# Three gate projection tiles as fill in the attention in place of two

## The diff under test

`F2` becomes 3. The attention takes a third gate tile (the kernel's tile 2), and its pieces stand at steps 15, 16, 18, 19, ..., 60, 61: two in every three steps in place of one. The halves then end at steps 25, 37, 49 and 61 in place of 36 and 60. Tile 3, the first of the convolution, is now the odd one that is prepared in the attention, and lies beside tile 1 in the keys' region. Loads on SP stand at n = 20 and 40 in place of 32, casts on VectorE at n = 10, 30 and 50 in place of 10 and 48, and GpSimd makes a third low part, after all queries and keys have been turned. Everything behind is counted from F2: the delta rule keeps its 304 pieces, AFTER becomes 44, and 32 pieces are left beside the gating. The last two steps of `load_gating` would lie past the loop in `sp_4` and are issued behind it.

```diff
-        w3x = [rowsr[:, 1, :, P * i:P * i + P] for i in range(2)]
+        w3x = [rowsr[:, 1, :, P * i:P * i + P] for i in range(PAIRS)]
...
-        F2 = 2
+        F2 = 3
...
-            return tuple(w3x) if i == 1 else (w3hi[:, i % 2], w3lo[:, i % 2])
+            return (w3x[i - 1], w3x[i]) if i in (1, 3) else (w3hi[:, i % 2], w3lo[:, i % 2])
...
-        fill_at.update({15 + 3 * j: 1 for j in range(PIECES)})
+        fill_at.update({15 + 3 * j // 2: 1 for j in range(2 * PIECES)})
...
-                if n == 2 * PER:
-                    load_w3(sp, 2)
+                if n in (20, 40):
+                    load_w3(sp, 1 + n // 20)
...
-                if n in (10, 3 * PER):
-                    split_hi(dve, 1 if n == 10 else 2)
+                if n in (10, 30, 50):
+                    split_hi(dve, 1 + n // 20)
...
             split_lo(pool, 2)
+            pool.wait_ge(q_mm, 16)
+            split_lo(pool, 3)
...
+            for step in range(2 * NF - AFTER, ZT + 2):
+                load_gating(sp, step)
```

## What the kernel has to compute

```python
h = rms_norm(x, norm_g) * (1.0 + scale[:, None]) + shift[:, None]
p = h @ w_in
(sb_q, sb_k, sb_v, sb_z, dn_q, dn_k, dn_v, dn_z, dn_b, dn_a,
 merge_sb, merge_dn) = jnp.split(p, IN_SPLITS, axis=-1)
o_sb = from_heads(stick_breaking_attention(qa, ka, va)) * jax.nn.silu(sb_z)
o_dn = gated_delta_rule(qb, kb, vb, beta, log_decay)
o_dn = rms_norm(o_dn, dn_norm_g) * jax.nn.silu(z_dn)
y = (jax.nn.sigmoid(merge_sb) * (o_sb @ w_branch_sb)
     + jax.nn.sigmoid(merge_dn) * (o_dn @ w_branch_dn))
out = y @ w_out
return x + gate[:, None] * out
```

## The kernel as it stood

| | us |
|---|---|
| median of 3 runs | 1009.69 (1009.57 to 1011.82) |
| the profiled execution | 1010.35 |
| its span | 1008.5 |
| TensorE busy | 967.7 (96%) |
| VectorE busy | 527.7 (52%) |
| ScalarE busy | 321.8 (32%) |
| GpSimd busy | 192.6 (19%) |

### Profiler output for the unedited kernel

How to read it: one execution, slowest core, us unless ns; L and a number is a source line. 1 busy time by engine, 2 the same in 40 slices (tenths; PEclk the granted TensorE clock), 3 DMA queues, 4 the chain that set the end, 5 groups by cost and what they waited for, 6 DMA issues and landing times.

```text
span 1008.5 us, 14265 instructions
## 1 busy us (share of the span) xinstructions
PE 967.7 (96%) x5795; PEld 812.5 (81%) x5795; DVE 527.7 (52%) x764; ACT 321.8 (32%) x732; POOL 192.6 (19%) x96
## 2 busy tenths in 40 slices
PE   4999999999999899999999999999999989999998
PEld 3889999678777688888787788888888778788886
DVE  3776896688668345445323438023334466654422
ACT  6452111467766522121361111123222551110000
POOL 0001120150001011211222121200001015873000
PEclk9799999999999999999999999999999999999999
DMA  9851600611211121121222153611211675336231
GB/s 322 226 172 29 182 2 22 217 32 30 49 40 28 32 71 42 42 63 42 63 74 94 46 153 105 177 44 53 63 47 49 238 261 168 126 125 209 85 104 62
DMA packets 120587, 100.58 MB, mean 100 GB/s; under 512 B 18023, under 2 KB 100544, under 8 KB 120266
## 3 DMA queue, kind: packets, MB, share of 16 engines
q1 hardware_dynamic: 90218, 76.07, 25.0%
q10 hardware_dynamic: 30304, 23.60, 7.8%
HBM read 73.44 MB, written 24.12 MB: 97 GB/s over the span
## 4 chain that ended last, share of the span: by engine, by line
PE 78%; DVE 6%; DMA 5%; ACT 4%; POOL 3%; issue 2%; SPq 0%; ACTq 0%; DVEq 0%
PE psum L759 36%; PE psum L267 7%; PE psum L268 7%; PE psum L269 7%; DMA sg<-z_scratch 3%; PE psum L1005 3%; PE psum L990 2%; DVE stick L1100 2%; PE psum L976 2%; PE psum L1328 1%; PE psum L978 1%; ACT sg L1902 1%; POOL hlo L1931 1%; PE psum L382 1%; POOL sg L1940 1%
## 5 line engine op out<-in xcount | busy, mean ns | idle before, releaser
L759 PE MATMUL psum<-hhi,w3hl 128*128 128x512 f32 x1120 | 370.7, 401 | 4.0 <-SPq L253 2.2
L759 PEld LDWEIGHTS psum<-hhi,w3hl 128*128 128x128 f32 x1120 | 211.8, 189 | 49.8 <-issue 4.6
L759 PE MATMUL psum<-hlo,w3hl 128*128 128x512 f32 x560 | 219.3, 392 | 0.0
L748 POOL TENSOR_TENSOR w3hl<-w3raw,w3hl 128x1024 fp32r<-128x1024 f32 x43 | 104.6, 2433 | 521.5 <-DVE w3hl L741 521.5
L759 PEld LDWEIGHTS psum<-hlo,w3hl 128*128 128x128 f32 x560 | 106.1, 190 | 21.8 <-issue 1.9
L1100 DVE TENSOR_TENSOR_SCAN stick<-stick,zero 128x1024 f32<-128x1024 f32 (+7 forms) x64 | 95.3, 1524 | 31.3 <-ACT stick L1050 31.1
L267 PE MATMUL psum<-w1hi,hhi 128*128 128x256 f32 (+2 forms) x320 | 99.2, 310 | 0.0
L269 PE MATMUL psum<-w1hi,hlo 128*128 128x256 f32 (+2 forms) x320 | 98.1, 307 | 0.0
L268 PE MATMUL psum<-w1lo,hhi 128*128 128x256 f32 (+2 forms) x320 | 98.1, 306 | 0.0
L759 PE MATMUL psum<-ohi,w3hl 128*128 128x512 f32 x256 | 79.6, 390 | 4.0 <-issue 4.0
L741 DVE CAST w3hl<-w3raw 128x1024 fp32r<-128x1024 f32 x43 | 34.4, 799 | 72.0 <-DMA w3raw<-in_w_in 33.7
(11 more groups left out here) (221 smaller groups left out, 1428.1 us busy)
## 6 DMA issues: line engine op xcount, KB each, us to landing
z_scratch<-zst ACTq DMA_DIRECT2D x44, 256.0 KB, 2.2
w3raw<-in_w_in ACTq DMA_DIRECT2D x20, 512.0 KB, 4.2
ada<-in_ada_w SPq DMA_DIRECT2D x16, 512.0 KB, 5.7
w3raw<-in_w_in SPq DMA_DIRECT2D x16, 512.0 KB, 4.0
sg<-z_scratch SPq DMA_DIRECT2D x8, 1024.0 KB, 4.9
xrow<-in_x SPq DMA_DIRECT2D x4, 1024.0 KB, 6.1
w1raw<-in_w_in SPq DMA_DIRECT2D x4, 1024.0 KB, 8.4
adag<-in_ada_w SPq DMA_DIRECT2D x8, 512.0 KB, 4.4
```

The source lines that it names most:

```text
L748: nc.gpsimd.tensor_tensor(lo, w3raw[:], cast(hi), ALU.subtract).then_inc(w3_lo, 1)
L759: t = nc.tensor.matmul(out_, a[:, kt, :], moving[b][:, kt, 512 * half:512 * half + 512], start=(ends[0] and kt == k0 and m == 0), stop=(en ...
```

## Measured

Change in run time: +0.3%.

| | before | after |
|---|---|---|
| median of 15 runs each, us | 1010.29 | 1013.71 (1010.61 to 1016.67) |
| the profiled execution's span | 1008.5 | 1012.6 |
| TensorE busy | 967.7 | 969.2 |

One of the 15 executions before took 2244.74 us and stands outside the ratio; the others took 1008.80 to 1012.91. The ratio of the runs is 1.003 with a 95% interval of 1.0017 to 1.0042: the changed kernel is slower by some 3.0 us (1.7 to 4.2). The forecast was +3.5.

What follows compares the result with a forecast made beforehand. It took TensorE to bound the kernel nearly everywhere. Attention +7.2, gating -3.2, clock +1.6, branch waits -1.6 and the end -0.5 sum to +3.5 us on 1009.7, so 1013.2, range 1009.2 to 1017.4.

Steps and rivals of the forecast that it cites:

- what ends the stage beside the gating: Stage beside the gating: weights end it now; after the change 10.7 us of pieces' time becomes waiting for gated outputs.
- The attention, +7.2: Attention: 16 pieces cost 11.2 us, gaps take back 4.3, added copies cost 0.3; bounds +5.9 and +11.5.
- the second 0.89: Attention, step 41: TensorE's wait for VectorE's low parts, of which the piece at step 40 fills 0.70 us.
- the first 0.89: Attention, step 37: TensorE's wait for the output's copy on ScalarE, expected to go as halves end at odd steps.
- The 0.20 at step 25: Attention, step 25: TensorE's wait of 0.20 us for VectorE's low parts, expected to be filled by a new piece.
- The gating, -3.2: Beside the gating: its end stays at 824.2, earlier weights let TensorE start at 824.3 in place of 827.48.
- The clock, +1.6: Start of branch projections: low clock after the wait, sized by eight matmuls at 352.66; bounds 0 and 2.1 us.
- The start of the kernel, with its 0: Lower bound of the clock's loss: after 7.18 us of idleness at kernel start the clock showed 1.00.
- The waits behind it, -1.6 and -0.5: Branch projections lose weight waits of 0.22 and 1.42; output projection loses its 0.33 wait and the pipeline's refill.
- Rival (b): Branch projections: tile 1's weights come late behind both halves of output weights, 4.1 us more, 1017.3; chance 0.12.
- (a): Attention: all eight gaps fill and it grows by only 5.9; total 1010.3 to 1011.9, say 1011.1; chance 0.38.
- (c): Attention: the 16 pieces lie wholly in TensorE's waits on ScalarE and VectorE, only -3.7 is left, 1006.0; chance 0.07.

Runs made afterwards that it cites:

- Experiment 4: The kernel before with its 16 pieces at steps 16, 19, ..., 61 in place of 15, 18, ..., 60; 1007.77 us, ratio 0.9982.
- experiment 10: The changed kernel with the edits of experiment 1, experiment 6 and experiment 7 together; 1009.89 us, ratio 1.0002.
- experiment 7: The changed kernel with the low part of the first branch tile's weights made on VectorE in place of GpSimd; 1012.37 us, ratio 1.0029.
- experiment 1: The changed kernel with 46 matmuls nobody reads added on TensorE in the wait ahead of the branch projections; 1013.08 us, ratio 1.0022.
- experiment 6: The kernel of experiment 1 with the output weights' two loads issued behind the first gates of the branch projections; 1012.40 us, ratio 1.0032.
- experiment 5: The changed kernel with gates put before each half's copy beside the left pieces, and their row loads issued one behind the other; 1020.62 us, ratio 1.0108.
- experiments 2: The kernel before with one gate tile in the attention in place of two, 64 pieces beside the gating; 1010.60 us, ratio 1.0007.
- experiment 8: Experiment 4 with the low parts of the last gate tile's and first branch tile's weights made on VectorE; 1005.57 us, ratio 0.9967.

## Looking back

### Why the prediction was right

**The bound, and what ends the stage beside the gating.** Right. The pieces ended 22.0 us after the first, and TensorE then waited 11.4 us for the gated outputs (forecast 10.7), with the weights ready 10 us earlier.

**The attention, +7.2; measured +6.3.** The mechanism held, the gaps gave more. 16 pieces at 0.69 are 11.0. Gone are 0.40, 0.70 of the second 0.89, the first 0.89, 0.37, 1.28 at step 51 (I had 1.07) and all of the 1.11 at step 61 (I had 0.70): 4.75. The 0.20 at step 25 stayed; I had counted it as filled. The copy added at step 25, charged at 0.3, cost nothing: the step grew by exactly 0.70. Experiment 4 shows the part on the odd ends by itself: 2.0 for the two gaps of the copies.

**The gating, -3.2; measured -2.5.** Mis-sized by the premise that the chain does not move: it ended 0.55 later. Output rows came later, of which 0.25 was left at the third pair of gates, and the products there lost 0.42 more beside GpSimd's low part, 4.58 in place of 4.16; 0.1 came back behind them. I had moved the cast into that slot and charged nothing for what stands beside it, and I had taken the loads as the chain's only limit. The collision costs 2.1 us of the chain; experiment 10 gets 1.1 of them back, since the low part then costs VectorE 1.2.

**The clock, +1.6; measured +2.5.** The mis-sized step is the choice of the row: I took the eight slow matmuls at 352.66 as the size, and 2.1 as the upper bound. After 11.4 us of idleness the low clock stayed for 14 matmuls, and experiment 7, after 11.3, lost 2.8. Both lie above that upper bound, which I had read from a stretch of 4 us. The start of the kernel, with its 0, was the wrong likeness. The Trainium skill (TensorE: Matmul & The Clock Gate, Part 1) makes the low clock the default, which activity releases; the trace agrees after this wait, at 0.50.

**The waits behind it, -1.6 and -0.5; measured -2.1.** Right in sum, and in part by luck. The wait of 0.33 in the output projection stayed (0.28); the rest came in the branch projections. There the waits went in part because TensorE was slowed by its clock: at a clock of 1.00 a wait of 1.06 was back (experiment 1), and it took the later loads of experiment 6 to remove it.

**Rival (b)** happened in its mechanism and not in its size. Tile 1's weights, issued at 826.35 behind the 2 MB, landed at 835.2, 8.9 us later in place of 5.3; its low part ended at 838.40. But TensorE, slowed by its clock, asked for it only at some 844.8. Against my 840.9, the weights were ready at 832.2 by the old count (6.25 less). The term that was too large is the 7.3 for each half of the output weights, one behind the other: issued together, they landed 6.0 and 8.3 us after their issues, at 830.7 and 833.5, so the second added 2.8. In experiment 5 TensorE did wait at tile 1, by 1.05.

**Rivals (a) and (c).** (a) is close: the attention grew by 6.3, between its 5.9 and my 7.2, and what kept the sum out of it were the clock, 0.9 more than charged, and the gating, 0.7 less than credited. (c) needed the pieces to be free; experiments 2 and 4 put a tile at 8.3 to 8.8.

**The counted whole.** The sum of the profiled spans is +4.1, of the runs +3.0 (1.7 to 4.2); the forecast, +3.5, lies between. That it came so close is partly luck: two errors of 0.9 us, in the attention and at the clock, cancelled each other, and the 0.7 of the gating is what is left of the difference.

### What to carry to other kernels

Moving work between two stages is worth what its *new* place hides minus what its *old* place turns into waiting: 11 us of work left a stage that another engine's chain ended, so the stage became only 2.5 us shorter, and the move cost 8.3. First shorten the chain that ends the stage (here two low parts, moved from GpSimd to VectorE at 1.2 us each, for 2.2 us), then ask how much fill it still needs. And look inside a change for parts that pay alone: the one step's shift of the pieces was worth 2.0 us without the third tile.

### What the runs showed of the hardware

- **VectorE and GpSimd side by side.** Products of 2.48 take 4.58 beside GpSimd's low part, low parts of 2.42 take 4.54, and GpSimd's 2.34 becomes 3.29. What the products lose follows how much of GpSimd's operation is left when they start: 1.7 us with 1.9 left (before), 2.1 with 2.3 left (after). The subtraction given to GpSimd saved nothing here; on VectorE alone it took 1.22.
- **The clock after a pause.** After 11.4 us without a matmul, some 5 us of dense matmuls ran at 0.50, a loss of 2.5 us (2.8 in experiment 7). A pause of 2.3 us went both ways: the clock stayed at 1.00 in the kernel before and fell to 0.50 in experiment 4, a loss of 1.6. After a pause of 0.79 us (experiment 8) the stage ran at 1.00.
- **A transfer behind large ones.** 256 KB behind 2 MB on the same queue landed after 8.9 us in place of 5.3 (9.7 us in experiment 5), and moving the 2 MB by one tile helped in one kernel by 1.3 us and cost 1.5 in another.
